# Output projection with tokens stationary, a gather for four experts at a time, and gate and up alternating by four matmuls

## The edit

The projection now has the tokens stationary: a tile is four of the 16 row blocks by 512 columns of w_out, four tiles make a block of 512 output columns, and the result comes out by tokens. Three weight buffers remain of four, and the fourth holds other data. The high and low parts of the normalized input (hn_hi, hn_lo) are made after each block, the low part on VectorE and no longer on GpSimd. The gather makes 256 columns (four experts) with each matmul, in eight steps, one before and one after the turn of each expert. The list of tokens is no longer waited for by the gather. Gate and up alternate by four matmuls. Small matmuls that nothing reads run while TensorE would wait for the routing. The branch for further units comes after an expert's gate and up, and the usual course is the first of two copies of the code behind it.

```diff
-DUO = 2
-DUOS = NE // DUO
-GROUP = 4
+QUAD = 4
+QUADS = NE // QUAD
+GROUPS = 8
+OUT_RING = 3
+BLOCKS = 4
+BLOCK = D // BLOCKS
...
+        HN_HI = STAGE + RING_BYTES * OUT_RING
+        HN_LO = WREG + SLOT_BYTES * WREG_SLOTS
+        hn_hi, _, _ = place("hn_hi", [P, NT, KC, P], F32R, HN_HI)
+        hn_lo, _, HN_END = place("hn_lo", [P, NT, KC, P], F32R, HN_LO)
+        yout = place("yout", [P, NT, D], F32, HN_HI)[0]
+        fgain = place("fgain", [P, D], F32, HN_LO)[0]
+        base[0] = max(HN_END, PHASE1_END)
+        x_t, _, X_END = place("x_t", [P, 4, 4, 4, C], F32, MIX)
+        slot_at = [WREG + SLOT_BYTES * n for n in range(WREG_SLOTS)]
+        slot_at += [STAGE + RING_BYTES, STAGE + RING_BYTES + SLOT_BYTES, STAGE + 2 * RING_BYTES,
+                    STAGE, STAGE + SLOT_BYTES, X_END, X_END + SLOT_BYTES]
+        w_slot = [place(f"w_slot{n}", [P, 2, PW], F32, at)[0] for n, at in enumerate(slot_at)]
+        y_hi, _, Y_LO = place("y_hi", [P, 2, F], F32R, STAGE + 2 * RING_BYTES + SLOT_BYTES)
+        y_lo = place("y_lo", [P, 2, F], F32R, Y_LO)[0]
...
+            def load_out(q):
+                eng.wait_ge(chunk_done, OUT0 + q - OUT_RING + (1 if q >= OUT_RING else 0))
+                b, cg = q // 4, HEADS_FIRST[q % 4]
+                eng.dma_start(raw[q % OUT_RING][:, :, :].rearrange("p a b -> p (a b)").rearrange("p (c n) -> p c n", c=4),
+                              w_out_rows[:, 4 * cg:4 * cg + 4, b * BLOCK:(b + 1) * BLOCK])\
+                   .then_inc(raw_in[q % OUT_RING], 16)
...
+            for q in range(OUT_RING + 2):
+                load_out(q)
             eng.wait_ge(mix_hi_ready, KC)
             eng.wait_ge(mix_lo_ready, KC)
-            for m in range(RING, N_OUT):
-                load_out(m, m % RING)
-                if m - RING < WREG_SLOTS:
-                    load_static(m - RING)
-            for n in range(WREG_SLOTS, SLOTS):
-                if (n - WREG_SLOTS) % 2 == 0:
-                    eng.wait_ge(chunk_done, OUT0 + N_OUT - RING + 1 + (n - WREG_SLOTS) // 2)
-                load_static(n)
+            for q in range(OUT_RING + 2, N_OUT):
+                load_out(q)
+                if q - OUT_RING - 2 < WREG_SLOTS:
+                    load_static(q - OUT_RING - 2)
+            for n, freed in ((7, N_OUT - 2), (9, N_OUT - 1), (10, N_OUT)):
+                eng.wait_ge(chunk_done, OUT0 + freed)
+                for m in range(n, {7: 9, 9: 10, 10: SLOTS}[n]):
+                    load_static(m)
...
-            for g in range(KC // GROUP):
-                for t in range(NT):
-                    cs = slice(g * GROUP, (g + 1) * GROUP)
-                    eng.wait_ge(hn_hi_ready, NT * g + t + 1)
-                    eng.tensor_tensor(hn_lo[:, t, cs, :],
-                                      h_res[:, t, :].rearrange("p (q c) -> p c q", c=KC)[:, cs, :],
-                                      hn_hi[:, t, cs, :].bitcast(F32), ALU.subtract).then_inc(hn_lo_ready, 1)
...
+            def block_out(b):
                 for t in range(NT):
-                    eng.activation(ps[:, 7, (NT * b + t) * P:(NT * b + t + 1) * P], h_s[b][:, t, :], ACT.Square,
-                                   accum_out=stat[:, ds(HSQ + t * N_OUT + m, 1)]).then_inc(h_sq, 1)
-            def project(i, s, last=False):
-                m = RING * i + s
-                n = OUT0 + m
-                eng.wait_ge(chunk_done, n + 1)
-                at_least(eng, o_back, m - 1)
-                eng.activation(o_t[s % 2][:, :], ps[:, s % 2, 0:TX], ACT.Copy).then_inc(acc_out, 1)
-                if s == 0:
-                    hi(n + 3, 3, chunk_use(3, "out", i))
-                elif not last:
-                    hi(n + 3, s - 1, chunk_use(s - 1, "out", i + 1))
-                if not (is0(i) and s == 0):
-                    h_squares(m - 1, (s - 1) % 2)
+                    eng.wait_ge(h_ready, NT * b + t + 1)
+                    eng.activation(sq_junk[:, :], h_res[:, t, b * BLOCK:(b + 1) * BLOCK], ACT.Square,
+                                   accum_out=stat[:, HSQ + BLOCKS * t + b:HSQ + BLOCKS * t + b + 1]).then_inc(h_sq, 1)
+                    eng.wait_ge(h_sq, NT * b + t + 1)
+                qs = slice(b * BLOCK // KC, (b + 1) * BLOCK // KC)
+                for t in range(NT):
+                    eng.activation(hn_hi[:, t, :, qs],
+                                   h_res[:, t, b * BLOCK:(b + 1) * BLOCK].rearrange("p (q c) -> p c q", c=KC),
+                                   ACT.Copy).then_inc(hn_hi_ready, 1)
...
+            def x_out(n):
+                g = n // GROUPS
+                eng.wait_ge(S.x_gathered, n + 1)
+                for j in range(2):
+                    kc = 2 * (n % GROUPS) + j
+                    eng.activation(x_row(g, kc),
+                                   ps[:, (1, 7)[n % 2], j * QUAD * C:(j + 1) * QUAD * C].rearrange("p (u s) -> p u s", u=QUAD),
+                                   ACT.Copy, scale=g2pc[:, kc:kc + 1]).then_inc(S.x_ready, 1)
...
+            def residual(b):
+                for t in range(NT):
+                    h = h_res[:, t, b * BLOCK:(b + 1) * BLOCK]
+                    if t == 0:
+                        eng.wait_ge(block_done, b + 1)
+                    else:
+                        eng.wait_ge(chunk_done, OUT0 + 4 * b + 4)
+                    eng.tensor_tensor(h, ps[:, OUT_BANKS[b % 2][t], :], h, ALU.add).then_inc(h_ready, 1)
+            def turned_scaled(b):
+                for t in range(NT):
+                    eng.wait_ge(h_turned, NT * b + t + 1)
+                    at_least(eng, logits_done, NT * (b - 1) + t + 1)
+                    eng.tensor_tensor(h_t[:, t, :].rearrange("p (i n) -> p i n", i=4),
+                                      ps[:, TURN_H[t], :].rearrange("p (i n) -> p i n", i=4),
+                                      col[:, ROW_G2 + 4 * b:ROW_G2 + 4 * b + 4].unsqueeze(2).to_broadcast([P, 4, P]),
+                                      ALU.mult).then_inc(h_t_ready, 1)
+            def rest(b, t):
+                qs = slice(b * BLOCK // KC, (b + 1) * BLOCK // KC)
+                eng.wait_ge(hn_hi_ready, NT * b + t + 1)
+                eng.tensor_tensor(hn_lo[:, t, :, qs],
+                                  h_res[:, t, b * BLOCK:(b + 1) * BLOCK].rearrange("p (q c) -> p c q", c=KC),
+                                  hn_hi[:, t, :, qs].bitcast(F32), ALU.subtract).then_inc(hn_lo_ready, 1)
...
+            rest(BLOCKS - 1, 0)
...
+            rest(BLOCKS - 1, 1)
...
+            def select_quad(g):
+                for t in range(NT):
+                    eng.tensor_tensor(sel[:, t, :, :, :],
+                                      slot_no[:, :].unsqueeze(1).unsqueeze(1).to_broadcast([P, QUAD, 2, C]),
+                                      rank[:, t, QUAD * g:QUAD * g + QUAD].unsqueeze(2).unsqueeze(2)
+                                      .to_broadcast([P, QUAD, 2, C]), ALU.is_equal).then_inc(S.sel_ready, 1)
...
+            def by_hi(q, cc, t):
+                b, j, s = q // 4, q % 4, q % OUT_RING
+                c = 4 * HEADS_FIRST[j] + cc
+                w = w_hi[s][:, 4 * cc:4 * cc + 4, :].rearrange("p a n -> p (a n)")
+                for k, mix in enumerate((mix_hi, mix_lo)):
+                    eng.matmul(ps[:, OUT_BANKS[b % 2][t], :], mix[:, c, t * P:(t + 1) * P], w,
+                               start=(j + cc + k == 0), stop=False, skip_group_check=True)
+            def by_lo(q, cc, t):
+                b, j, s = q // 4, q % 4, q % OUT_RING
+                c = 4 * HEADS_FIRST[j] + cc
+                w = w_lo[s][:, 4 * cc:4 * cc + 4, :].rearrange("p a n -> p (a n)")
+                return eng.matmul(ps[:, OUT_BANKS[b % 2][t], :], mix_hi[:, c, t * P:(t + 1) * P], w,
+                                  start=False, stop=(j == 3 and cc == 3), skip_group_check=True)
+            for q in range(N_OUT - 1):
+                b, j = q // 4, q % 4
+                eng.wait_ge(hi_ready, OUT0 + q + 1)
+                if j == 0:
+                    at_least(eng, h_ready, NT * (b - 1))
+                    if b < 2:
+                        eng.wait_ge(acc_out, OUT0)
+                if j == 1 and b > 0:
+                    for t in range(NT):
+                        turn_h(b - 1, t)
+                for cc in range(4):
+                    if b == 0:
+                        mix_ready(4 * HEADS_FIRST[j] + cc)
+                    for t in range(NT):
+                        by_hi(q, cc, t)
+                if j == 2 and b > 0:
+                    for t in range(NT):
+                        logits(b - 1, t)
+                eng.wait_ge(lo_ready, OUT0 + q + 1)
+                for cc in range(4):
+                    for t in range(NT):
+                        ins = by_lo(q, cc, t)
+                        if j == 3 and cc == 3 and t == 0:
+                            ins.then_inc(block_done, 1)
+                ins.then_inc(chunk_done, 1)
...
+            def keep_running(n):
+                for _ in range(n):
```

(282 more changed lines are left out.)

108 lines of the change are left out of this document (17 added, 91 removed).

## The program it belongs to

```python
h = h + jnp.concatenate([lru_out, att_out], axis=-1) @ w_out[l]
h = h + hier_moe(rmsnorm(h, norm2_g[l]), router_g_w[l], ...)
out = rmsnorm(h, final_norm_g)[:, N_META:]

def hier_moe(x, rg_w, rg_b, re_w, re_b, w_gate, w_up, w_down):
    # top-1 of 4 groups, then top-2 of the 4 experts in it; gate: (tokens, 16), mostly zero
    ...
    for e in range(N_EXPERTS):
        he = jax.nn.silu(xt @ w_gate[e]) * (xt @ w_up[e])
        y = y + gate[:, e:e + 1] * (he @ w_down[e])
```

## Baseline

| what | us |
|---|---|
| time, median of 3 runs (lowest, highest) | 955.04 (954.09, 956.88) |
| the profiled execution's own time | 957.85 |
| its span in the profile | 956.1 |
| first matmuls of the output projection to their end | 324.6 to 430.0 |
| routing, up to the first gather | 430.0 to 454.1 |
| experts, from the first gather to the last down matmul | 454.1 to 933.8 |
| last combine, norm and store | 933.8 to 956.1 |

### Its profile

How to read it: one execution, slowest core, us unless ns; L and a number is a source line. 1 busy time by engine, 2 the same in 40 slices (tenths; PEclk the granted TensorE clock), 3 DMA queues, 4 the chain that set the end, 5 groups by cost and what they waited for, 6 DMA issues and landing times.

```text
span 956.1 us, 13947 instructions
## 1 busy us (share of the span) xinstructions
PE 881.5 (92%) x5563; PEld 607.5 (64%) x5563; DVE 412.2 (43%) x638; ACT 294.4 (31%) x566; POOL 63.3 (7%) x101
## 2 busy tenths in 40 slices
PE   3999999998999999992999999899999999999992
PEld 2898999998999999992644443544344444344330
DVE  4664655556877754437312232033222233222224
ACT  5433334445777644423111110111011111111002
POOL 3000000001222300005000000000000000000000
PEclk9999999999999999995799999799999999999996
DMA  8354544447656599770499999899999999999952
GB/s 236 83 142 117 144 136 132 132 137 188 178 163 171 135 326 313 208 294 0 171 395 421 421 421 421 325 417 422 421 421 421 421 421 421 421 421 420 421 247 88
DMA packets 151935, 267.48 MB, mean 280 GB/s; under 512 B 9569, under 2 KB 126402, under 8 KB 126914
## 3 DMA queue, kind: packets, MB, share of 16 engines
q1 hardware_dynamic: 151890, 266.85, 75.9%
HBM read 264.74 MB, written 2.10 MB: 279 GB/s over the span
## 4 chain that ended last, share of the span: by engine, by line
PE 83%; DVE 5%; DMA 5%; ACT 3%; issue 2%; SPq 1%; POOL 1%; DVEq 0%; POOLq 0%; ACTq 0%
PE ps L1543 24%; PE ps L1560 12%; PE ps L1300 9%; PE ps L1301 9%; PE ps L1302 9%; PE ps L1516 7%; DMA raw<-in_w_in 5%; PE ps L1576 5%; DVE w_lo L843 2%; ACT w_hi L588 2%; PE ps L1506 1%; PE ps L1371 1%; PE ps L1553 1%; SPq L375 1%; PE ps L1369 1%
## 5 line engine op out<-in xcount | busy, mean ns | idle before, releaser
L1543 PE MATMUL ps<-w_slot,x_t 128*64 128x512 f32 x1024 | 241.6, 604 | 0.0
L1300 PE MATMUL ps<-xt_hi,w_hi 128*128 128x272 f32 (+1 forms) x640 | 191.5, 299 | 0.7 <-DVE xt_lo L850 0.7
L1302 PE MATMUL ps<-xt_hi,w_lo 128*128 128x272 f32 (+1 forms) x640 | 184.4, 288 | 0.0
L1301 PE MATMUL ps<-xt_lo,w_hi 128*128 128x272 f32 (+1 forms) x640 | 184.4, 288 | 0.0
L1543 PEld LDWEIGHTS ps<-w_slot,x_t 128*64 128x64 f32 x1024 | 77.5, 137 | 121.4 <-issue 120.4
L843 DVE TENSOR_TENSOR w_lo<-raw,w_hi 128x2048 fp32r<-128x2048 f32 x56 | 128.1, 2290 | 47.3 <-ACT w_hi L588 47.2
L1170 DVE SCALAR_TENSOR_TENSOR h_res<-ps,gates,h_res 128x1024 f32<-128x1024 f32 x64 | 82.2, 1284 | 137.2 <-PE ps L1576 137.2
L588 ACT ACTIVATE w_hi<-raw 128x2048 fp32r<-128x2048 f32 x56 | 107.0, 1911 | 76.9 <-DMA raw<-in_w_in 55.9
L1300 PEld LDWEIGHTS ps<-xt_hi,w_hi 128*128 128x128 f32 x640 | 122.7, 192 | 4.4 <-issue 2.9
L1301 PEld LDWEIGHTS ps<-xt_lo,w_hi 128*128 128x128 f32 x640 | 122.6, 192 | 0.3
L1302 PEld LDWEIGHTS ps<-xt_hi,w_lo 128*128 128x128 f32 x640 | 122.4, 191 | 0.0
(11 more groups left out here) (236 smaller groups left out, 878.2 us busy)
## 6 DMA issues: line engine op xcount, KB each, us to landing
w_slot<-in_exp_w_gate SPq DMA_DIRECT2D x64, 1024.0 KB, 11.4
w_slot<-in_exp_w_up SPq DMA_DIRECT2D x64, 1024.0 KB, 12.8
w_slot<-in_exp_w_down SPq DMA_DIRECT2D x64, 1024.0 KB, 11.6
raw<-in_w_in SPq DMA_DIRECT2D x40, 1024.0 KB, 5.7
raw<-in_w_out SPq DMA_DIRECT2D x16, 1024.0 KB, 7.5
h_res<-in_x SPq DMA_DIRECT2D x2, 1024.0 KB, 6.0
out<-yout SPq DMA_DIRECT2D x4, 512.0 KB, 2.8
fgain<-in_final_norm_g SPq DMA_DIRECT2D x1, 1024.0 KB, 20.8
```

What stands on the lines that cost most here:

```text
L1300: eng.matmul(o, w_hi[s][:, c, :], act_hi[:, c, t0:], start=(k == 0), stop=False, skip_group_check=True)
L1301: eng.matmul(o, w_hi[s][:, c, :], act_lo[:, c, t0:], start=False, stop=False, skip_group_check=True)
L1302: return eng.matmul(o, w_lo[s][:, c, :], act_hi[:, c, t0:], start=False, stop=(k == KC - 1), skip_group_check=True)
L1543: ins = eng.matmul(ps[side * C:(side + 1) * C, bank, :], x[:, 2 * j + c, :], w_slot[slots[side]][:, half, c * F:(c + 1) * F], start=(j + c ...
```

## Measured

Run time went up by 9.6%.

The kernel with the change takes 1047.66 us (median of four runs, 1043.45 to 1048.84) against 955.12 us (median of four): the ratio is 1.096, with a 95% interval of 1.092 to 1.099. The profiled execution's span is 1045.3 us, 89.2 us longer than before.

What follows compares the result with a forecast made beforehand. The prediction took the weight stream to bound the experts, at 29.9 us each. Savings of 13 (projection), 8 (routing), 7 (first gather), 8 (stream's end) and 4 (branch) sum to 40 us, so 915 us, between 902 and 934.

Steps and rivals of the forecast that it cites:

- whatever TensorE does: Expert stage: the weight stream, at a DMA share of 1.01 and 421 GB/s, takes 29.9 us per expert regardless of TensorE.
- the strongest way to the other side: Gate and up: runs of four lose the halves' overlap, 7 us more per expert, about 975 us; slower had chance 0.04.
- Projection: Projection before the experts: matmuls of 512 columns shorten each of sixteen tiles from 6.63 us, saving about 13 us.
- Routing: Routing after the projection: slow steps in 11.82 us were taken for VectorE and GpSimd contention; some 8 us go.
- First gather: First gather after routing: clock kept up, 256 columns per matmul, lists behind it; first slots come free about 7 us earlier.
- The end of the stream: End of the experts: the gather no longer trails the stream; of 11 us from last weights to last down, some 8 go.
- the branch: Branch for further units: its idle time, with the dip of the clock, may give 4 us more.
- the 2 us per expert: Expert stage: the wider gather saves TensorE about 2 us per expert, which the stream hides.

## Looking back

### Why the prediction was wrong

The prediction was 915 us, in a range of 902 to 934; the measured time is 1047.66 us, slower than the 955.12 us before by 92.5 us.

**The main cause: gate and up at runs of four.** The changed kernel issues four matmuls on one column half of the array and then four on the other, where it was two and two. Of such a block of eight calls (16 instructions in the trace) the first two calls and the last two then run with the other half idle. The block takes 5.35 us in place of 3.63, the busy time of gate and up rises from 241.6 to 351.3 us, and the experts' stretch, from the first gather to the last down matmul, from 479.7 to 589.8 us. With the order by two put back and everything else of the change kept, the kernel took 936.83 us: 110.8 us of the time hang on this one order. With the order by four put alone in the old kernel it took 1085.05 us.

**The step that failed.** The prediction said that the weights of an expert take 29.9 us to stream "whatever TensorE does", let that set the pace of the experts, and kept gate and up at its old pace in the sum. The runs show TensorE setting the pace: an expert takes 36.9 us of it (589.8 over 16), and the stream falls from 421 to about 350 GB/s, waiting for slots. In the kernel before, too, the trace has no wait of TensorE for a weight transfer in the experts. Its 30.0 us per expert (479.7 over 16) lay so close to the 29.9 us of the stream that either could be taken for the limit, and it had no slack for a longer gate and up.

The Trainium skill, in "TensorEngine Tiling (Array Packing)", Tiling Modes, Key Properties, states that tiles operate independently and that different ones can run matmuls in parallel. The trace agrees only for a fitting order: parallel by two (3.63 us), in part by four (5.35 us). The same place says "Mode switching requires drain"; the combines, the matmuls that add an expert's outputs back to the tokens' rows, use 64 rows by 128 columns, gate and up 128 by 64. With the combines moved so that two blocks follow each other, 32 instructions took 8.90 us in place of 10.70, which agrees. But a combine also takes both column halves, so no run tells the drain from that.

**The other side named, but under-priced.** The prediction named this very loss as the strongest way to the other side, at half as much again, 7 us per expert, and gave 975 us, with a chance of 0.04 for a slower kernel. Per expert it was 6.9 us (109.7 us over 16), as said; the total was not. Seven times 16 is 112 us, and on 915 us that is 1027 us. The prediction gives no working for its 975 us, 52 us less; that is room for slack that the trace did not have, as TensorE was busy for 30.00 of 30.00 us in the experts before. The other 20 us are terms of the sum that fell short, below.

**Projection, 13 us expected.** Its end came 9.2 us earlier. The tile takes 6.13 us where 5.8 were expected (5.4 for the matmuls, 0.4 for turns and logits). The matmuls cost 5.45 us (16 in 3.63 or 3.64 and 8 in 1.81 or 1.82); the turns and logits 0.64 us per tile (0.87 and 1.70 us in four), the term that was too small.

**Routing, 8 us expected.** From the end of the projection to the first gather it became 11.9 us shorter (24.1 to 12.2). The prediction put the 8 us down to contention of VectorE and GpSimd, which wrote hn_lo (the low part of the normalized input) meanwhile. The traces fit: five steps of VectorE with two SBUF inputs each took 10.2 us together before and 1.3 us once GpSimd had no part of it, the first of them 0.36 us in place of 2.08, while the reductions beside them, with one input, took 0.16 us both times. The Trainium skill, in "SBUF — State Buffer", "SBUF: two separate sides", states that a VectorE operation with two SBUF inputs and a GpSimd operation that reads SBUF share a pair of ports as an exclusive lock; the trace agrees. The rest goes with shorter waits of VectorE for TensorE (2.20 and 2.02 us before, 0.33 us after). No run moved hn_lo alone.

**First gather, 7 us expected.** The prediction reckoned that the first weight slots come free 7 us earlier, counted from the end of routing. With the order by two, the first transfer of expert weights after the routing is issued at 442.2 us, 21.6 us after the projection's end (420.5 us); before it was 466.35 less 430.0, 36.4 us. With the order by four it is issued 1.9 us later, at 444.1 us. Routing and gather together gave 14.8 us by two, where 15 were expected, but that is chance: routing gave 11.9 us of it and the gather 2.9. The 32 gather matmuls took 4.13 us in place of 7.06, but 1.68 us of matmuls for the lists of tokens, which the prediction put behind the gather, run in the midst of it.

**The end of the stream, 8 us, and the branch, 4 us.** Neither shows as time, even by two. There the experts' stretch is 479.8 us, as it was. The idle time of 4.2 us at the branch is gone, the stream ran at 421 GB/s without the dip there, and the last weights came at about 895.6 us, but the last down ended at 912.5 us: TensorE trailed by 17 us, where it was 9 before (the transfers ended at about 924.8 us there, not at the 922 us that was taken). What TensorE won it lost again. Its gather fell from 70.2 to 37.4 us, the 2 us per expert that were expected, but its idle time in the stretch rose from 8.7 to 36.3 us: between combines (28.6 us against 6.5), and before the down matmuls (10.8 against 2.8, with fewer gather matmuls to fill it). The prediction took the saving as hidden by the stream; it went into these waits. No run took them away, so their share is read from the trace and not shown.

So without the order by four the rest of the change gives 18 us (a ratio of 0.981, 0.976 to 0.985; 20.5 us between the two profiled executions), not 40: the 21 us won ahead of the experts, and nothing in them.

### What to carry to other kernels

Where two column halves of the array are to work at once, alternate their matmuls by one or two, and count the breaks: by four, each stretch between two breaks paid for two calls alone at its start and two at its end. Compare the busy time of a group with its count and the mean of one: if only the first moves, it is overlap that moved. Where two engines both look fully busy, ask of the trace which of them waits for the other. When the other side of a forecast is named, price it by the same full sum as the likely case.

### What the runs showed of the hardware that was not expected

In these runs a column half started its matmuls two calls (four instructions) ahead of their turn, and not further: by four, 16 instructions took 5.35 us when a combine (the matmuls that add the outputs back) stood on each side, and 32 took 8.90 us when none stood between. What sets these two calls no run shows.

The granted clock also fell now and then in the kernel with the order by two: six of the 15 windows of 30 us from 460 to 910 us were granted 0.94, a mean of its two levels of 1.2 and 2.4 GHz, the one from 760 to 790 us with TensorE busy for 28.09 us of 30. In its chain four blocks of 16 instructions, at 484, 631, 778 and 897 us, each behind a wait of about 1.5 us for VectorE, took 5.3 us in place of 3.63; such a wait stands in every expert but the first, and behind most of them the block took its usual time. The kernel before was granted 1.00 in all the windows from 625 to 895 us.
